# A Strassen FFN whose results are finished one pair later: the order of work on VectorE and ScalarE

**Trace summary.** One profiled execution on the slowest core, in us unless ns is written; L12 is line 12 of the kernel. 1 busy time (PEld: TensorE's weight loads), 2 busy tenths in 40 slices (PEclk: granted clock), 3 DMA queues, 4 the chain that ended last, 5 costly groups with the idle time before them and its releaser, 6 DMA issues.

```text
span 2906.7 us, 43256 instructions
## 1 busy us (share of the span) xinstructions
PE 2631.5 (91%) x17691; PEld 2570.2 (88%) x17691; DVE 1875.9 (65%) x2301; ACT 1114.3 (38%) x1480; POOL 57.4 (2%) x115
## 2 busy tenths in 40 slices
PE   4899999999987889999969999999999797998998
PEld 3899998999986789999968999999999587998988
DVE  7756767765563775766777575767555457757575
ACT  4433424323353442433444242342234534424242
POOL 0000000010000000000000000001100000000000
PEclk7999999999998999999989999999999998999999
DMA  2221212222345122221212222132124531212222
GB/s 95 73 88 59 88 59 86 82 63 73 96 149 206 58 66 80 73 87 60 73 43 87 73 73 87 59 96 76 59 77 140 181 125 59 87 59 73 73 69 77
DMA packets 212936, 246.26 MB, mean 85 GB/s; under 512 B 7318, under 2 KB 201586, under 8 KB 212738
## 3 DMA queue, kind: packets, MB, share of 16 engines
q1 hardware_dynamic: 206688, 234.38, 24.9%
q0 software_dynamic: 3728, 5.35, 0.6%
q10 hardware_dynamic: 2322, 3.77, 0.4%
HBM read 236.02 MB, written 7.44 MB: 84 GB/s over the span
## 4 chain that ended last, share of the span: by engine, by line
PE 56%; DVE 25%; ACT 9%; DMA 6%; issue 2%; DVEq 0%; SPq 0%; ACTq 0%
PE psum L1450 39%; PE psum L1541 14%; DVE W L858 8%; DVE raw L866 5%; DMA raw<-in_ffn_w_in 4%; ACT W L481 3%; DVE F L1032 2%; ACT F L596 2%; DVE F L1017 2%; PE psum L1486 1%; DVE H L1039 1%; ACT XF L499 1%; DMA raw<-in_cache_mem_k 1%; ACT H L551 1%; DMA raw<-in_cache_mem_v 1%
## 5 line engine op out<-in xcount | busy, mean ns | idle before, releaser
L1541 PE MATMUL psum<-XF,W 128*128 128x320 f32 x7392 | 1163.6, 321 | 185.7 <-ACT F L596 157.8
L1541 PEld LDWEIGHTS psum<-XF,W 128*128 128x128 f32 x7392 | 1150.5, 198 | 198.5 <-ACT F L596 169.6
L1450 PE MATMUL psum<-H,W 128*128 128x320 f32 x5760 | 851.4, 309 | 8.3 <-DVE H L1039 3.3
L1450 PEld LDWEIGHTS psum<-H,W 128*128 128x128 f32 x5760 | 846.0, 188 | 13.0 <-DVE H L1039 5.4
L481 ACT ACTIVATE W<-raw 128x1024 fp32r<-128x1024 f32 x472 | 501.3, 1062 | 739.5 <-DVE F L956 366.2
L858 DVE TENSOR_TENSOR W<-raw,W 128x1024 fp32r<-128x1024 f32 x472 | 578.5, 1226 | 230.4 <-ACT W L481 206.6
L1450 PE MATMUL psum<-XF,W 128*128 128x320 f32 x2304 | 347.6, 312 | 10.0 <-DVE F L1208 10.0
L1450 PEld LDWEIGHTS psum<-XF,W 128*128 128x128 f32 x2304 | 342.9, 190 | 11.4 <-DVE F L1208 10.5
L956 DVE TENSOR_TENSOR F<-psum,rstd 128x640 f32<-128x640 f32 x104 | 85.8, 825 | 264.4 <-PE psum L1450 261.3
L551 ACT ACTIVATE H<-F 128x320 fp32r<-128x320 f32 (+1 forms) x192 | 95.1, 495 | 301.3 <-DVE F L1032 153.8
L866 DVE TENSOR_TENSOR raw<-raw 128x1024 f32<-128x1024 f32 x132 | 161.7, 1225 | 4.5
(11 more groups left out here) (141 smaller groups left out, 1358.7 us busy)
## 6 DMA issues: line engine op xcount, KB each, us to landing
raw<-in_ffn_w_in SPq DMA_DIRECT2D x176, 512.0 KB, 4.6
raw<-in_ffn_w_out SPq DMA_DIRECT2D x32, 1024.0 KB, 5.0
raw<-in_mix_w_in SPq DMA_DIRECT2D x16, 1024.0 KB, 5.3
raw<-in_xattn_wkv SPq DMA_DIRECT2D x16, 1024.0 KB, 5.3
raw<-in_cache_mem_k SPq DMA_DIRECT2D x16, 1024.0 KB, 5.0
raw<-in_cache_mem_v SPq DMA_DIRECT2D x16, 1024.0 KB, 4.9
raw<-in_ffn_w_out SPq DMA_DIRECT2D x16, 768.0 KB, 4.4
raw<-in_mix_w_out SPq DMA_DIRECT2D x8, 1024.0 KB, 5.0
```

The lines of the kernel that those rows point to most:

```text
L1450: last = mm(out, lhs(a, o), rhs(b, o), start=(k == 0 and n == 0), stop=(k == K - 1 and n == 2))
L1541: last = mm(bank(out, e, 0, HT), w_half(a, h)[:, e * 4 + k, :], form(FORMS[s])[:, b, k, :], start=(start and k == 0 and n == 0), stop=(k = ...
```

**Old kernel.**

- runs, median: 2904.13 us
- profiled execution: 2908.53 us
- its span, first to last instruction: 2906.7 us
- mean granted clock of TensorE: 0.953
- PE, DVE, ACT busy: 91%, 65%, 38%
- products of line 1541 (7392 matmuls): 1163.6 us busy, 185.7 idle before them
- products of line 1450 with H and W (5760): 851.4 us busy, 8.3 idle before them
- longest chain of work, by engine: PE 56%, DVE 25%, ACT 9%, DMA 6%

**Computes.**

```
x = x + 0.5 * swiglu_ffn(rms_norm(x, ffn_norm[l, i]), ffn_w_in[l, i], ffn_w_out[l, i])

def swiglu_ffn(h, w_in, w_out):
    g, u = jnp.split(h @ w_in, 2, axis=-1)      # 1024 x 5632
    return (jax.nn.silu(g) * u) @ w_out         # 2816 x 1024
```

**Patch.** Nothing of the arithmetic changes; the order of the instruction lists on ACT and DVE does, one place on PE, and who makes two copies in the prologue.

- The fourth result of pair i is finished inside pair i + 1, on both engines (`last_normed`, `last_gated`; `last_result` after the last pair of a group).
- On ACT, a pair starts with the copy of slot A; splits 4 to 6 come as early as their products allow; the second and third copy come before the silus.
- On DVE, a pair starts with combine(mid1), then the scaling; the four weight sums leave `split` and stand at chosen places (`weight_sums`), the first two with a wait of their own for the load (`loads_before` counts it).
- In the first pair of an FFN, the late forms come after the first copy, and ACT's root after the second. PE's norm matmuls move behind p2.
- In the prologue, ACT instead of DVE copies the two transposed memory blocks, both wait for them before the forms, and the forms come by kind: first halves, second halves, differences; the sums of squares come last.

```diff
@@ ScalarE, pair
-                c.take("prod_ready")
-                if first:
-                    act.wait_ge(S["sq_added"], 7 * (4 * l + 3 * w + 1))
-                middle(mid1, A, 1)
-                split(h + 4)
-                c.take("prod_ready")
-                if first:
-                    rms()
-                    last_form()
-                split(h + 5)
-                silu(mid1)
-                c.take("prod_ready")
-                middle(mid2, A, 3)
-                split(h + 6)
-                result_hi(mid1, 2 * i, 0)
-                c.take("prod_ready")
-                middle(mid5, C, 2)
-                split(h + 7)
-                c.take("prod_ready")
-                split(h + 8)
-                silu(mid5, -1.0)
-                c.take("prod_ready")
-                split(h + 9)
-                result_hi(mid5, 2 * i + 1, 1)
-                silu(mid2)
-                c.take("prod_ready")
-                split(h + 10)
-                result_hi(mid2, 2 * i, 1)
-                silu(last_res)
-                result_hi(last_res, 2 * i + 1, 0)
+                if first:
+                    third_form()
+                c.take("prod_ready")
+                if first:
+                    act.wait_ge(S["sq_added"], 7 * (4 * l + 3 * w + 1))
+                middle(mid1, A, 1)
+                split(h + 4)
+                if first:
+                    late_forms(G_FFN[w])
+                c.take("prod_ready")
+                split(h + 5)
+                if first:
+                    last_form()
+                if i:
+                    silu(last_res)
+                c.take("prod_ready")
+                split(h + 6)
+                middle(mid2, A, 3)
+                if first:
+                    rms()
+                c.take("prod_ready")
+                middle(mid5, C, 2)
+                silu(mid1)
+                if i:
+                    result_hi(last_res, 2 * i - 1, 0)
+                split(h + 7)
+                result_hi(mid1, 2 * i, 0)
+                silu(mid5, -1.0)
+                result_hi(mid5, 2 * i + 1, 1)
+                c.take("prod_ready")
+                split(h + 8)
+                silu(mid2)
+                c.take("prod_ready")
+                split(h + 9)
+                result_hi(mid2, 2 * i, 1)
+                c.take("prod_ready")
+                split(h + 10)
@@ VectorE, the weight sums leave split
+            def weight_sums(h, *which):
+                for i in which if weights_at(h)[0] else ():
+                    if i < 2:
+                        dve.wait_ge(S[f"raw_full{i}"], loads_before(h, i) + 32)
...
+                    TT(out, a, b, ALU.add).then_inc(s, 1)
@@ VectorE, pair (the old one is lines 1044 to 1085)
+                if first:
+                    third_form()
+                    split(h + 4)
+                    late_forms(G_FFN[w])
+                    last_values(G_FFN[w])
+                combine(mid1, B, STEPS * n + 2, 3 * n + 1)
+                if first:
+                    split(h + 5)
+                    last_form()
+                    split(h + 6)
+                    first_item(I_FFN[w], 1)
+                    normed(mid1, 0, both)
+                else:
+                    if i:
+                        last_normed(before, both)
+                    normed(mid1, 0, both)
+                    split(h + 4)
+                    if i:
+                        last_gated(before, both)
+                    split(h + 5)
+                    split(h + 6)
+                weight_sums(h + 7, 0)
+                gated_up(mid1, mid1[:, HT:T], 1.0)
+                combine(mid5, A, STEPS * n + 5, 3 * n + 3)
+                if i:
+                    result_lo(last_res, 2 * i - 1, 0)
+                result_lo(mid1, 2 * i, 0)
+                normed(mid5, 1, both)
+                split(h + 7)
+                combine(mid2, C, STEPS * n + 6, 3 * n + 2)
+                weight_sums(h + 7, 1)
+                gated_up(mid5, mid5[:, HT:T], -1.0)
+                normed(mid2, 1, both)
+                weight_sums(h + 7, 2)
+                split(h + 8)
+                gated_up(mid2, mid2[:, HT:T], 1.0)
+                split(h + 9)
+                result_lo(mid5, 2 * i + 1, 1)
+                weight_sums(h + 7, 3)
+                split(h + 10)
+                result_lo(mid2, 2 * i, 1)
+            def last_result(i, A, both):
+                last_normed(A[i % 2], both)
+                last_gated(A[i % 2], both)
                 result_lo(last_res, 2 * i + 1, 0)
@@ VectorE, prologue
+            dve.wait_ge(S["mem_copied"], 2)
...
+            for k in range(4):
+                first_half(k, G_FFN[0])
+            split(0)
+            for k in range(4):
+                second_half(k, G_FFN[0])
+                if k == 1:
+                    split(1)
+            weight_sums(0, 0, 1, 2)
+            split(2)
+            for k in range(4):
+                differ(k)
+                difference(k, G_FFN[0])
+            weight_sums(0, 3)
+            split(3)
             for m in range(KC):
+                add_square(m)
@@ TensorE, pair
                 product(1, h + 1, B, True, ready[1])
+                pe.wait_ge(S["m_copied"], 3 * n + 1)
+                product(2, h + 2, A, False, ready[2])
                 if first:
                     norm_item(I_FFN[w])
-                pe.wait_ge(S["m_copied"], 3 * n + 1)
-                product(2, h + 2, A, False, ready[2])
```

More of the change, by code:

```diff
@@ L575, in _ @@
             c.note("item_ready", N_PRO)
-            c.take("item_done", 6)
-            c.note("item_done", 2)
+            c.take("item_done", 4)
+            c.note("item_done", 4)
             c.take("par_ready")
+            for i in range(2):
+                act.wait_ge(S["item_ready"], N_PRO)
+                c.own()
+                nc.scalar.activation(memT[:, :, i * P:(i + 1) * P], slot(2 + i).rearrange("p (k t) -> p k t", k=KC),
+                                     ACT.Copy).then_inc(S["mem_copied"], 1)
+                c.did("mem_copied")
+            for k in range(4):
[5 more added lines that the diff above has]
+                    split(1)
             for m in range(KC):
[L580 to L583, removed]
+                if m == 2:
+                    split(2)
                 if m >= 3:
@@ L1042, in _, with last_normed @@
             pairs_done = [0]
-            def pair(w, i, A, B, C, h, first, both):
-                n = pairs_done[0]
-                pairs_done[0] += 1
-                split(h + 4)
-                if first:
-                    last_values(G_FFN[w])
-                combine(mid1, B, STEPS * n + 2, 3 * n + 1)
-                if first:
-                    first_item(I_FFN[w], 1)
-                    last_form()
-                normed(mid1, 0, both)
-                split(h + 5)
-                gated_up(mid1, mid1[:, HT:T], 1.0)
-                split(h + 6)
-                result_lo(mid1, 2 * i, 0)
-                split(h + 7)
-                combine(mid5, A, STEPS * n + 5, 3 * n + 3)
-                normed(mid5, 1, both)
-                split(h + 8)
-                gated_up(mid5, mid5[:, HT:T], -1.0)
-                combine(mid2, C, STEPS * n + 6, 3 * n + 2)
-                normed(mid2, 1, both)
-                split(h + 9)
-                result_lo(mid5, 2 * i + 1, 1)
-                gated_up(mid2, mid2[:, HT:T], 1.0)
-                dve.wait_ge(S["prod_ready"], STEPS * n + 7)
+            def last_normed(A, both):
+                dve.wait_ge(S["prod_ready"], STEPS * pairs_done[0])
                 s = step("gate_f32")
@@ L1078, in pair, with last_gated @@
                                                    in1=rstd[:, 0:HT], op0=ALU.mult, op1=ALU.mult).then_inc(s, 1)
-                split(h + 10)
-                result_lo(mid2, 2 * i, 1)
+            def last_gated(A, both):
                 if both:
@@ L1084, in pair @@
                     gated_up(last_res, bank(A, 1, 0, HT), -1.0)
+            def pair(w, i, A, B, C, h, first, both):
+                n = pairs_done[0]
+                A, before = A[i % 2], A[(i + 1) % 2]
+                if first:
[39 more added lines that the diff above has]
+                result_lo(mid2, 2 * i, 1)
+                pairs_done[0] += 1
+            def last_result(i, A, both):
+                last_normed(A[i % 2], both)
+                last_gated(A[i % 2], both)
                 result_lo(last_res, 2 * i + 1, 0)
@@ L1551, in pair @@
                          lambda k: v + 2 * k + 2, lambda k: v + 17, lambda k: v + 18 + k,
[L1552 removed]
+                         lambda k: v + N_FORM)
+                if n == 0:
+                    ready = (lambda k: k + 1, lambda k: 5 + 2 * k, lambda k: 6 + 2 * k, lambda k: 13 + k) + ready[4:]
+                if not first:
+                    ready = (None,) * STEPS
                 if i < 2:
```

140 lines of the change are left out of this document (83 added, 57 removed).

**Outcome.** The edit saved 4.0% of the run time.

The changed kernel takes 2790.76 us (median of four runs, 2787.16 to 2793.49) against 2906.33 us before, run beside it: ratio 0.960, 95% interval 0.9578 to 0.9622. The forecast was 2781. The profiled execution took 2789.88, its span is 2788.1, against the forecast of 2784.5 for it.

A forecast was written before the change was run, and what follows sets the result against it. TensorE, busy 91%, was taken to stand waiting for ACT's late PSUM copy. 153.7 + 11 - 1 - 33 - 7 = 124 us off gave 2780 off the median, stated as 2781; own range 2760 to 2805, 8 in 10 2757 to 2822.

The forecast's parts named there:

- The stall and its pool: Steady pairs: PE waits at product 2 for ACT's late copy; stall and slow clock, 153.7 us in 12 stretches, come back.
- Rival (c): Steady pairs: the stall is one of memory, order cannot remove it, only the ends' 33 us are new: 2937 us; chance 0.03.
- Rival (d): FFNs running almost unbroken: copies come first but PE cannot keep its clock, 7% lost on 1090 us: 2857 us; chance 0.04.
- VectorE's slack of 0.5 us in a pair: Steady pairs: DVE needs 24.25 us with its waits, 0.5 below PE's 24.77, so DVE is what is late next.
- Rival (a): Every pair: DVE becomes the bound, at 25.6 us a pair 26 us more, 2807 us; chance 0.12.
- Its sign: Sign of DVE as the bound: pairs of 25 us and more, with PE waiting for splits at p1.
- The copy's spare time of 1.3 us: Steady pairs: ACT has copied mid1' 12.9 us after p4's end, PE reaches p2' after 14.15, so the stall goes.
- Group ends: Start of output items: last product's tail comes late, stalls of 2.2 us at 8 ends, 3.8 at 4: 33 us lost.
- the slow clock: Group ends: clock falling behind the new stalls costs 0 to 20 us over 12 places; 7 taken.
- The step: Group ends: the last product's tail follows DVE's whole list while PE arrives earlier; a loss of 33 us plus 7 for clock.
- First pairs: First pair of each FFN, reordered: 4 us gained in three FFNs, 1 lost in the prologue; 11 gained, between -15 and +27.
- the list of what would show it: Signs of being right: waits for ACT's copy fall from 157.8 to about 40 us, nearly all before p5 in first pairs.

**Why the prediction was right, and where it was not.**

**The stall and its pool: right, in both parts.** The 12 stretches of the earlier trace rows, whose matmuls would take 707.5 us by the prediction, take 707.22 (the sum below). That is 154.0 less than before, where 153.7 less 1 was forecast. The other 11.3 of the 165.3 us came ahead of these stretches, where 11 were booked.

```profile
sum 707.22, PE 704.94 PEld 704.01 DVE 606.24 ACT 364.88 POOL 0.00; mean PE 58.75 PEld 58.67 DVE 50.52 ACT 30.41 POOL 0.00
```

Deferral as the cause is shown both ways (2788.7 with it alone, 2952.2 without it). Rival (c), memory, is out: no buffer was added, and the wait went. Rival (d) is out: the granted clock is 1.00 in each of the 12 stretches, and in the window over the four pairs of the second group (columns as in the earlier trace rows; the clock is the 1.00):

```profile
225.91:324.47 98.56, 98.56 (x674) 98.56 (x673) 78.81 (x94) 50.09 (x67) 0.00 (x0) 1.00 0.28 86
```

**VectorE's slack of 0.5 us in a pair: right**, 0.46, and real: 1.26 us of work more in 28 pairs cost 20 us. The Trainium skill ("VectorE: DVE Perf Modes", section "The DRAIN you can't avoid") has it that a semaphore between VectorE's operations costs nothing extra; by that the slack would have been 24.77 - 22.8 = 2.0 us, an estimate. The measured 0.46 us bears out the 0.07 us per foreign wait that the rows gave. Rival (a) was thus close. Its sign, PE waiting for a split at p1, is there in third groups alone, 0.57 us four times, 2.3 us against the 1 booked.

**The copy's spare time of 1.3 us: 1.06**, and what is late beyond it is paid in full.

**Group ends: the mechanism and the waits right, the slow clock too small, the price taken for granted.** The output stages took 46.6 us more, against 33 + 7. The waits in them grew by 29.8 us (33.1 against 3.3), against the 33; slower matmuls took 16.8, against the 7. These 6.6 us more than forecast, less the 1.6 by which the pairs came out better, make nearly all of the 5.4 us by which the profiled execution lies above the forecast for it.

The step says that the last product's tail "comes after DVE's whole list" and that PE "arrives earlier". Two kernels show that putting the product off is not what costs: the deferral alone does it too and pays 7.1 us (634.0 against 626.9), and without the deferral the rest of the change pays 30.2 (657.1). What counts is when VectorE's list ends, measured from PE's last product. In the second group its low part of mid2 ends 5.95 us after that product in the changed kernel (first row below; the product ends at 324.47), and 3.10 us after it with the deferral alone (second row; 325.95). The items want it after about 5.4. From the group's p0 (225.91 and 225.16) the low part ends after 104.5 and 103.9 us, the last product after 98.6 and 100.8: of the 2.85 us, 2.2 are PE's earlier arrival, as the step has it, and 0.6 VectorE's longer way.

```profile
329.93 0.49 DVE L1109 TENSOR_TENSOR H<-F,H 128x320 fp32r<-128x320 f32 x1
```

```profile
328.56 0.49 DVE L1047 TENSOR_TENSOR H<-F,H 128x320 fp32r<-128x320 f32 x1
```

What the step had wrong is that it took those 40 us as the price of the change, when splits that the output stage needs 14 and 21 us later simply stood in front. With the two orders swapped 49 us came back.

**First pairs: near.** In the second FFN p2, p4 and p5 start 8.5, 19.1 and 29.1 us after p0 (forecast 8.3, 18.6, 28.5). From p0 to the second pair's p2 the three later FFNs gained 3.4, 4.8 and 4.0 us (forecast 4 each), and the prologue's pair lost 2.1 (forecast 1). The waits for the copy are 59.7 us, not about 40: one of them, 25.1 us, is p2 of the prologue, where p2 was forecast at 64.0 and came at 64.57; its wait was in the sum but not in the list of what would show it. The four before p5 are 22.1 together.

**What the prediction did not ask** is which of the moves was needed. It booked the gain to the new order as a whole. The deferral was needed; the rest, measured, is worth nothing with it and costs 46 us without it.

**What to carry to other kernels.**

Before changing a whole schedule, find the one item in front of the late instruction and move that alone; then try the rest as separate kernels, since parts of an order can cancel (40 us in the pairs against 40 at the group ends). Where one engine has half a microsecond of slack in 25, any gain of the other shows up as lateness at the next hand-over, so look there: what stands in front of the last results, and when is it needed?

**What the runs showed of the hardware.**

A stall of TensorE cost more than its length. In the 12 groups of pairs, PE's busy time for the same matmuls grew, for each us of idle time added there, by 0.43 us with the copy behind two splits (31.8 for 74.4), 0.50 with the sums in the splits (28.5 for 56.8), 0.50 and 0.49 with one and three sums more (5.5 for 11.1, 26.6 for 54.1) and 0.49 without the deferral (58.2 for 119.8), each against the changed kernel. With the stalls of the deferral alone it was 0.31 (9.5 for 30.5). The mean granted clock of the whole span was 0.970 in the changed kernel and 0.959, 0.962, 0.967, 0.962, 0.953 and 0.973 in these, in that order; the last has shorter waits in its output stages.

The clock does not fall behind every stall. Of the two pairs with the same wait of 1.94 us shown above, one took 26.45 us and one 24.90; in the 5.3 us behind the stall the granted clock was 0.68 in the first (a part of it at 1.2 GHz) and 1.00 in the second (2.4 GHz), columns as in the earlier trace rows:

```profile
243.96:249.30 5.34, 5.34 (x26) 5.34 (x27) 3.77 (x4) 0.00 (x0) 0.00 (x0) 0.68 0.00 0
272.35:277.70 5.35, 5.35 (x36) 5.35 (x37) 4.76 (x7) 1.91 (x3) 0.00 (x0) 1.00 0.61 194
```

No run here shows what decides between the two. The Trainium skill ("TensorE: Matmul & The Clock Gate", section "Part 1: The HAM clock gate (the "warmup" mystery)") says that the gate follows how busy the engine has been of late. The lower mean clocks of the five kernels with more waiting agree with that.
